# Decoder block on eight cores: another tile order in the projection, later own weights, earlier bias tables and ada_w pieces

### What does this kernel compute?

```python
# x (2, 8192, 1024), 8 heads x 64, blocks of 256 keys, top 3, D_FF 2816
mod = silu(c) @ ada_w + ada_b          # shift1, scale1, gate1, shift2, scale2, gate2
h = rms_norm(x, norm1_g) * (1 + scale1) + shift1
q, k, v, p, g_attn, g_pool = split(h @ w_in)
q, k = rms_norm(heads(q)), rms_norm(heads(k))
attn = moba_attention(q, k, heads(v), rel_bias)      # own block and the 3 best past blocks, T5 bias
pool = (multiscale_pool(p) per group @ pool_w) * pool_scale
merged = sigmoid(g_attn) * (attn @ w_branch_attn) + sigmoid(g_pool) * (pool @ w_branch_pool)
x = x + gate1 * (merged @ w_out)
h2 = rms_norm(x, norm2_g) * (1 + scale2) + shift2
u_g, u_v = split(causal_dwconv(h2 @ w_up, conv_w, conv_b))
x = x + gate2 * ((silu(u_g) * u_v) @ w_down)
```

### What was edited?

The two own tiles of each fourth block no longer come in the order of the sequence: six blocks without own work come first, then one own block and two others in turn, and the halo tiles after 40 tiles. The x tiles are asked for three positions ahead, the first three among the ada_w loads. The six loads of weights that own tiles alone need are made one by one, after the matmuls of every second tile. The bias tables get a third buffer and are loaded two heads ahead of use in place of one; the ada_w pieces are loaded one step before they are added. The durations that the scheduler assumes are others. The diff, cut to its core, with some of the code told in remarks:

```diff
-            ... dur=(0.42 if in_.dtype == F32 else 0.12),        # TR; model only, as the next ones
+            ... dur=(0.42 if in_.dtype == F32 else 0.08),
-            P.op(q, ..., dma=sem, dur=2.0 + nb / 120000.0)        # DMA
+            P.op(q, ..., dma=sem, dur=3.0 + nb / 80000.0)
-            ... dur=0.08 + 8 * fs(out) / 900.0)                   # RECIP
+            ... dur=0.12 + fs(out) / 155.0)
-            ... dur=0.3)    ... dur=0.5)                          # RSQ, its two instructions
+            ... dur=0.22)   ... dur=0.62 + 0.13 * n)
...
+        def xload(pos):
+            if pos < 66:
+                wt = order[pos]
+                DMA('sync', xt[pos % 3], xw_v[wt] if wt < 64 else xh_d[wt - 64], (), [('xt', pos % 3)], 'xt%d' % (pos % 3))
+        blo = [bb_ for bb_ in range(32) if bb_ % 4 != 3]
+        border = blo[:6]
+        for i_ in range(8):
+            border += [4 * i_ + 3, blo[6 + 2 * i_], blo[7 + 2 * i_]]
+        border += blo[22:]
+        ...
+        order = [2 * bb_ + u_ for bb_ in border for u_ in range(2)]
+        order = order[:40] + [64, 65] + order[40:]
-        border = list(range(24)) + [27, 24, 31, 25, 26, 28, 29, 30]
-        order = order[:16] + [64, 65] + order[16:]
         for kt in range(8):
             DMA('sync', adaw[kt % 4], ...)
+            if kt in (3, 4, 5):
+                xload(kt - 3)
...
-        CDMA(Wqp[:, :, 0:512], ..., cast=True, reads=['G1rep'])
-        CDMA(Wqp[:, :, 512:1024], ..., cast=True, reads=['G1rep'])
-        for gq in range(4):
-            CDMA(Wg[:, :, gq * 512:(gq + 1) * 512], ..., cast=True)
+        def w_own(i, after):          # the same six loads, one per call, each also behind the operation `after`
+            ...
         def stageA(pos, wt):
-            DMA('sync', xt[s3], xw_v[wt] if wt < 64 else xh_d[wt - 64], (), [('xt', s3)], 'xt%d' % s3)
...
-        Tnear = [T2b([640], F32, 'Tnear') for _ in range(2)]
+        Tnear = [T2b([640], F32, 'TnearA'), T2b([640], F32, 'TnearB'), Alloc(126, 129)([640], F32, 'TnearC')]
         def p2_near(h):               # the load alone, into Tnear[h % 3]
+        def near_fix(h):              # the STT on the loaded table, before in p2_near
...
         for pos in range(66):
             if pos + 1 < 66:
                 stageA(pos + 1, order[pos + 1])
+            xload(pos + 3)
             stageB(pos, order[pos])
+            if pos % 2 == 0 and pos < 12:
+                w_own(pos // 2, P.last)
...
         # ada_steps: before, step kt loads piece kt and at once multiplies and adds it
+            def step(kt):
+                if kt == 0:
+                    ld(0)
+                    ld(1)
+                else:
+                    acc(kt - 1)
+                    ld(kt + 1)
+            def tail_ld():            # acc(7) and the bias loads; finish() has the matmuls alone
...
                     for j in range(2):
                         p2_q(h + 1, j)
-                    p2_near(h + 1)
+                    p2_near(h + 2)
+                    near_fix(h + 1)
...
-                if gi >= 8 and gi % 6 == 2 and asteps:
+                if gi >= 8 and gi % 6 == 2 and asteps and gi < 68:
                     asteps.pop(0)()
+            while asteps:
+                asteps.pop(0)()
```

More of the change, by code:

```diff
@@ L390, in TR @@
         def TR(out, in_, ident, R, W):
-            P.op('tensor', lambda e: e.transpose(out, in_, ident), R, W, dur=(0.42 if in_.dtype == F32 else 0.12),
+            P.op('tensor', lambda e: e.transpose(out, in_, ident), R, W, dur=(0.42 if in_.dtype == F32 else 0.08),
                  mode=(rk(in_.shape[0]), rk(fs(in_)), in_.dtype == F32, True))
@@ L399, in DMA @@
             nb = fs(out) * out.shape[0] * (4 if out.dtype == F32 else 2)
-            P.op(q, lambda e: e.dma_start(out=out, in_=in_), R, W, dma=sem, dur=2.0 + nb / 120000.0)
+            P.op(q, lambda e: e.dma_start(out=out, in_=in_), R, W, dma=sem, dur=3.0 + nb / 80000.0)
         def TT(eng, out, in0, in1, op, R, W):
@@ L426, in RECIP, with CDMA @@
         def RECIP(out, in_, R, W):
-            P.op('vector', lambda e: e.reciprocal(out, in_), R, W, dur=0.08 + 8 * fs(out) / 900.0)
+            P.op('vector', lambda e: e.reciprocal(out, in_), R, W, dur=0.12 + fs(out) / 155.0)
         crr = [0]
-        def CDMA(out, in_, W, cast=False, reads=()):
+        def CDMA(out, in_, W, cast=False, reads=(), after=None):
             crr[0] += 1
@@ L434, in CDMA @@
             DMA(q, out, in_, reads, W, 'c%d' % crr[0])
+            if after is not None:
+                P.last.deps.append(after)
         def RSQ(out, in_, n, inv, kin, kout):
             P.op('gpsimd', lambda e: e.tensor_scalar(out=out, in0=in_, scalar1=inv, scalar2=EPS, op0=ALU.mult, op1=ALU.add),
-                 [kin], [kout], dur=0.3)
-            P.op('gpsimd', lambda e: e.tensor_tensor(out=out, in0=out, in1=negh[:, 0:n], op=ALU.pow), [kout, 'negh'], [kout], dur=0.5)
+                 [kin], [kout], dur=0.22)
+            P.op('gpsimd', lambda e: e.tensor_tensor(out=out, in0=out, in1=negh[:, 0:n], op=ALU.pow), [kout, 'negh'], [kout], dur=0.62 + 0.13 * n)
         G = Alloc(0, 2.5)
@@ L505, in build_nc @@
         CDMA(adabr[0:1], adab_d[:, 0:2048], ['adabr'])
+        def xload(pos):
[7 more added lines that the diff above has]
+        border += blo[22:]
+        bpos = {}
+        for i_, bb_ in enumerate(border):
+            bpos[bb_] = i_
+        order = [2 * bb_ + u_ for bb_ in border for u_ in range(2)]
+        order = order[:40] + [64, 65] + order[40:]
         for kt in range(8):
             DMA('sync', adaw[kt % 4], adaw_v[kt, :, 0:2048], (), [adak[kt % 4]], 'adaw%d' % (kt % 4))
+            if kt in (3, 4, 5):
+                xload(kt - 3)
             if kt == 0:
@@ L537, in build_nc @@
         STT(G1rep, psum[:, 1024:2048], 1.0, g1r, ALU.add, ALU.mult, [('ps', 2), ('ps', 3), 'g1r'], ['G1rep'])
-        CDMA(Wqp[:, :, 0:512], win_v[:, :, 0:512], [('Wqp', 0)], cast=True, reads=['G1rep'])
-        CDMA(Wqp[:, :, 512:1024], win_v[:, :, 1536:2048], [('Wqp', 1)], cast=True, reads=['G1rep'])
-        for gq in range(4):
-            CDMA(Wg[:, :, gq * 512:(gq + 1) * 512], win_v[:, :, 2048 + gq * 512:2560 + gq * 512], [('Wg', gq)], cast=True)
+        def w_own(i, after):
+            if i == 0:
+                CDMA(Wqp[:, :, 0:512], win_v[:, :, 0:512], [('Wqp', 0)], cast=True, after=after)
+            elif i == 1:
+                CDMA(Wqp[:, :, 512:1024], win_v[:, :, 1536:2048], [('Wqp', 1)], cast=True, after=after)
+            else:
+                g_ = i - 2
+                CDMA(Wg[:, :, g_ * 512:(g_ + 1) * 512], win_v[:, :, 2048 + g_ * 512:2560 + g_ * 512], [('Wg', g_)], cast=True, after=after)
         KS_v = KS.rearrange("(hp two) d t -> (two d) hp t", two=2)
@@ L726, in build_nc @@
         rb31 = T2b([8], F32, 'rb31')
-        Tnear = [T2b([640], F32, 'Tnear') for _ in range(2)]
+        Tnear = [T2b([640], F32, 'TnearA'), T2b([640], F32, 'TnearB'), Alloc(126, 129)([640], F32, 'TnearC')]
+        NK = ['TnearA', 'TnearB', 'TnearC']
         PT = [T2b([4, 256], BF16, 'PT') for _ in range(4)]
@@ L761, in p2_near @@
         def p2_near(h):
-            t = h % 2
-            DMA('sync', Tnear[t], traw_d[:, h, :], (), [('Tnear', t)], 'tn%d' % t)
+            if h < 8:
+                DMA('sync', Tnear[h % 3], traw_d[:, h, :], (), [NK[h % 3]], 'tn%d' % (h % 3))
+        def near_fix(h):
+            t = h % 3
             STT(Tnear[t], Tnear[t], rb31[:, h:h + 1], cmask, ALU.subtract, ALU.add,
-                [('Tnear', t), 'rb31', 'cmask'], [('Tnear', t)])
+                [NK[t], 'rb31', 'cmask'], [NK[t]])
         def p2_k(h, j):
@@ L865, in build_nc @@
         gq = []
-        late = []
+        late = None
+        vdone = False
+        fin_ = set()
         stageA(0, order[0])
@@ L881, in build_nc, with ready @@
                 if wt < 64 and wt % 2 == 1:
-                    done = bpos[wt // 2]
-            if done == 15:
+                    done = wt // 2
+                    fin_.add(done)
+            def ready(key, *bl):
+                if done in bl and key not in fin_ and all(b_ in fin_ for b_ in bl):
+                    fin_.add(key)
+                    return True
+                return False
+            if ready('h0', *range(16)):
                 kmean_half(0)
-                p2_k(0, 0)
-                p2_k(0, 1)
+            for j_ in range(3):
+                if ready(('k', j_), *range(8 * j_, 8 * j_ + 8)):
+                    p2_k(0, j_)
+            if ready('q0', 3, 7, 11, 15):
                 p2_q(0, 0)
[L888 to L895, removed]
             for _ in range(3 if len(gq) > 6 else 2):
@@ L898, in build_nc @@
                     gq.pop(0)()
-            if done == 28:
-                assert not gq
+            if ready('v', *range(24), 27, 31):
+                p2_vones(0)
+                for j_ in range(3):
+                    p2_v(0, j_)
+                p2_q(0, 1)
```

(36 more changed lines are left out.)

### What did one profiled run look like?

One profiled execution on the slowest core, in us unless ns is written; L12 is line 12 of the kernel. 1 busy time (PEld: TensorE's weight loads), 2 busy tenths in 40 slices (PEclk: granted clock), 3 DMA queues, 4 the chain that ended last, 5 costly groups with the idle time before them and its releaser, 6 DMA issues.

```text
span 2079.9 us, 39728 instructions; the slowest of 8 cores (2050.1 to 2079.9 us)
## 1 busy us (share of the span) xinstructions
PE 1823.9 (88%) x13700; PEld 1214.4 (58%) x13700; DVE 1108.0 (53%) x1486; ACT 1081.3 (52%) x1395; POOL 646.4 (31%) x609
## 2 busy tenths in 40 slices
PE   7669989988998788887788898998985999999998
PEld 3234545445554576665656676774432888888444
DVE  1445454455545555444444445333784788888322
ACT  1344444444444687685758697893322666666000
POOL 2555565666656000000000000002765444443000
PEclk9767888789999898998899898998997999999999
DMA  9944243244254422405150202222558643441332
GB/s 254 191 107 112 72 116 101 85 120 119 90 126 109 100 77 49 108 27 135 33 141 4 50 4 51 36 47 71 178 160 169 87 41 33 42 42 12 101 107 97
DMA packets 245741, 187.49 MB, mean 90 GB/s; under 512 B 158293, under 2 KB 211925, under 8 KB 244457
## 3 DMA queue, kind: packets, MB, share of 16 engines
q1 hardware_dynamic: 186378, 154.93, 26.9%
q0 software_dynamic: 59168, 30.02, 11.8%
HBM read 170.77 MB, written 44.12 MB: 103 GB/s over the span
## 4 chain that ended last, share of the span: by engine, by line
PE 72%; DMA 6%; issue 5%; ACT 5%; POOL 5%; DVE 4%; SPq 2%; DVEq 0%; ACTq 0%; POOLq 0%
PE psum L387 70%; ACT arena L395 4%; POOL arena L439 3%; PE psum L391 2%; DMA arena<-xw 2%; SPq L400 2%; POOL arena L403 2%; DVE arena L403 2%; DMA arena<-traw 2%; DMA arena<-ada_w 1%; DMA arena<-w_in 1%; ACT arena L419 1%; DVE arena L414 1%; DVE psum L403 1%; DVE arena L592 1%
## 5 line engine op out<-in xcount | busy, mean ns | idle before, releaser
L387 PE MATMUL psum<-arena 128*128 128x256 bf16 (+7 forms) x12572 | 1735.3, 298 | 163.4 <-ACT arena L395 65.8
L387 PEld LDWEIGHTS psum<-arena 128*128 128x128 bf16 (+3 forms) x12572 | 1141.4, 101 | 745.0 <-issue 391.3
L395 ACT ACTIVATE arena<-psum 128x1024 bf16<-128x1024 f32 (+2 forms) x731 | 639.2, 957 | 414.6 <-PE psum L387 360.3
L403 POOL TENSOR_TENSOR arena<-arena 128x1024 bf16<-128x1024 f32 (+3 forms) x211 | 343.4, 1636 | 327.5 <-ACT arena L395 142.4
L403 DVE TENSOR_TENSOR arena<-psum,arena 128x512 f32<-128x512 f32 (+6 forms) x245 | 151.6, 636 | 306.1 <-PE psum L387 152.6
L414 DVE SCALAR_TENSOR_TENSOR arena<-psum,arena 128x512 f32<-128x512 f32 (+1 forms) x354 | 266.0, 753 | 84.2 <-PE psum L387 58.0
L414 DVE SCALAR_TENSOR_TENSOR arena<-arena 128x1024 f32<-128x1024 f32 (+3 forms) x137 | 214.5, 1571 | 140.4 <-POOL arena L403 63.4
L395 ACT ACTIVATE arena<-psum,arena 128x512 f32<-128x512 f32 (+4 forms) x220 | 162.0, 737 | 139.4 <-PE psum L387 137.5
L395 ACT ACTIVATE arena<-arena 128x512 bf16<-128x512 f32 (+2 forms) x174 | 143.7, 826 | 122.7 <-DVE arena L403 61.6
L400 POOL DMA_DIRECT2D arena<-wba x1 | 0.8, 774 | 646.7 <-PE psum L387 646.7
L439 POOL TENSOR_TENSOR arena<-arena 128x1 f32<-128x1 f32 (+1 forms) x148 | 185.5, 1257 | 17.1 <-POOL arena L437 0.8
(11 more groups left out here) (24 smaller groups left out, 150.6 us busy)
## 6 DMA issues: line engine op xcount, KB each, us to landing
arena<-xw SPq DMA_DIRECT2D x80, 512.0 KB, 3.9
arena<-ada_w SPq DMA_DIRECT2D x32, 512.0 KB, 4.8
arena<-wup POOLq DMA_DIRECT2D x44, 256.0 KB, 5.1
arena<-ada_w SPq DMA_DIRECT2D x8, 1024.0 KB, 11.4
arena<-w_in POOLq DMA_DIRECT2D x8, 1024.0 KB, 36.9
VS<-arena SPq DMA_DIRECT2D x32, 256.0 KB, 2.6
KS<-arena SPq DMA_DIRECT2D x32, 256.0 KB, 2.6
SGS<-arena SPq DMA_DIRECT2D x8, 1024.0 KB, 7.0
```

The costliest lines, as they stand in the source:

```text
L387: P.op('tensor', lambda e: e.matmul(out, lhsT=lhsT, rhs=rhs, start=start, stop=stop), R, W, dur=d, mode=(rk(lhsT.shape[0]), rk(fs(lhsT)), ...
L395: P.op('scalar', lambda e: e.activation(out=out, in_=in_, func=func, **kw), R, W, dur=edur('scalar', fs(in_)) + (0.1 if 'accum_out' in kw ...
L403: P.op(eng, lambda e: e.tensor_tensor(out=out, in0=in0, in1=in1, op=op), R, W, dur=edur(eng, fs(out)))
```

### What were the times without the change?

| | |
|---|---|
| median of 3 runs | 2075.26 us |
| the profiled execution: its time, its span | 2081.6 us, 2079.9 us |
| spans of the cores in it | 2050.1 to 2079.9 us |
| busy, share of the span: TensorE, VectorE, ScalarE, GpSimd | 88%, 53%, 52%, 31% |
| chain of waits: TensorE, DMA, issue, ScalarE, GpSimd, VectorE, SyncE's queue | 72%, 6%, 5%, 5%, 5%, 4%, 2% |
| median from issue to landing: x tile, ada_w piece of 512 KB, w_in piece | 3.9, 4.8, 36.9 us |

### What happened to the run time?

New time over old: 0.9451, so faster.

The kernel after takes 1962.37 us, median of 4 runs (1960.16 to 1964.01), against 2075.67 us for the kernel before in the same comparison. The ratio is 0.9451, 95% interval 0.9434 to 0.9467: 113 us less. In some executions of any of these kernels the cores of one half of the chip (0 to 3, or 4 to 7) show a lower granted clock and the time is some per cent longer; the medians here leave these out, but in a milder form it holds for cores 4 to 7 in the projection of the profile before (clock 0.87, against 0.92 on cores 0 to 3), so that cores 0 to 3 are the fairer base.

A forecast was written before the change was run, and what follows sets the result against it. The prediction took TensorE to set the pace where the change acts, its idle or lowered-clock time being what can be won. 2075 - 55 (attention) - 20 (start) = 2000 us, range 1965 to 2040 us.

The forecast's parts named there:

- The later tiles: Later projection tiles: work per tile is unchanged, so they should gain or lose little; no term in the sum.
- The start: Projection from 34 to 121 us: own-tile weights spread over the first twelve tiles return 20 of TensorE's 43 us.
- Attention: Heads 1 to 4: earlier bias tables and ada_w pieces return 55 of 57 us of waits in the chain.
- The sum: Whole kernel: 2075 less 55 from attention and 20 from the start gives 2000 us.
- The other side: Plain tiles in front leave TensorE about 25 us more idle, attention returns only 15: 2085 us; slower had chance 0.04.

### Why the direction was right and the size was not

The forecast was 2000 us; the time is 1962.4. The main cause of the gain is the order of the instructions that the new assumed durations make, and the forecast gave it no term. With these durations alone, on the kernel before, the time was 1986.3 us; with all of the change but the durations it was 2030.4 us. The two gains, 89 and 45 us, come to more than the 113 of the whole, because either alone already takes 30 to 33 us off attention.

**The later tiles.** The prediction said that work per tile is unchanged, so the later projection tiles should gain or lose little; this is the step that failed. The work is unchanged, but TensorE takes its instructions in a fixed order, and that order was laid out for a GpSimd root of 0.5 us, which takes 1.69. TensorE came to instructions whose input was not ready, or whose PSUM bank (where a matmul puts its result) was still being read: from 121 to 600 us it waited 50.3 us, as a mean of the cores, for the VectorE product that applies the root to the keys and queries, and 24.2 us after the change. On cores 0 to 3 its idle time over the whole projection fell from 133.0 to 82.7 us. Its busy time fell too, from 539.8 to 523.1 us, at a granted clock of 0.92 before and 0.96 after. The Trainium skill ("TensorE: Matmul & The Clock Gate", "What's actually happening") says that "the default state is throttled, and activity releases the throttle"; the trace agrees so far as on these cores clock and busy share rose together (0.80 to 0.86 of the projection), and no run here changed the one without the other. It is not all that sets the clock: on cores 4 to 7 before, the clock was lower (0.87) at a higher busy share (0.83) than on cores 0 to 3.

**The start.** The prediction counted 20 us from asking later for the weights that only own tiles need (those whose queries and gates the core computes). In the first 121 us TensorE's idle time fell from 47.6 to 30.2 us as a mean of the cores, so the size was about right, but that is in part luck: with the weights asked for together again, and all else as after, 35.5 us were idle, so the later weights give 5 of the 17 us. With the new durations alone 41.8 us were idle. What the x tiles asked for earlier give was not tried alone. That this lead would reach the end by itself was wrong: with the whole change but the durations it was there at 121 us (32.7 us idle), and yet the projection ended at 673.2 us on cores 0 to 3, against 672.9 before. Only in the new instruction order does the rest of the change keep it: 627.1 us with the durations alone, 605.8 with all, 21 us. The later weights are only a part of these 21: asked for together again, they cost 4 us on these cores. The old tile order cost 8 us.

**Attention.** The prediction counted 55 of the 57 us that the chain of waits held for bias tables, ada_w pieces and SyncE's queue; the stage gave 26.7, and 49 us of those entries are still in the chain. It had also compared heads of 89 and 101 us that carry ada_w with a stretch of 74 us that doesn't; taken from the mask transposes of one head to those of the next, the heads without ada_w took 83 and 89 us before on core 0, and they too became shorter, by 5 and 6 us. The mechanism held for the tables, whose waits on VectorE went from 12 to 20 us on the cores to none. What a table cost TensorE is seen once a head before. On core 0 VectorE waits for the table, and behind it stands the copy that frees a PSUM bank; TensorE waits for that copy until 859.29 us (kernel before; start, us, instruction, wait before it):

```profile
856.98 2.08 DVE L414 SCALAR_TENSOR_TENSOR arena<-arena 128x640 f32<-128x640 f32 x2 [4.36 <-DMA arena<-traw]
858.98 0.17 DVE L421 COPY arena<-psum 128x16 f32<-128x16 f32 x1
```

```profile
859.29 3.00 PE L387 MATMUL psum<-arena 128*128 128x256 bf16 x13 [4.58 <-DVE arena L421]
```

Such waits of TensorE for copies took 17.5 us of attention before, as a mean of the cores, 0.6 after, 2.7 with all of the change but the durations, and 0.6 with the durations alone, although VectorE then still waited 12 to 18 us for the tables. So either half of the change takes the same waits away, which fits that their gains in attention don't add up. Part of the gain turned into waits of TensorE for exponentials, 50.5 us before and 61.9 after. TensorE's busy time in attention fell by 16 us, at a granted clock of 0.92 before and 0.95 after.

The mis-sized part is ada_w: asking for a piece one step ahead did not take its wait away, 30.5 to 34.1 us on the cores before and 33.1 to 43.0 after. SyncE's timeline of the kernel after on core 0 (start, us, instruction) shows one case, and the line of VectorE's timeline behind it the addition that needed the piece:

```profile
783.29 0.48 SPq L400 DMA_DIRECT2D arena<-traw  x1
783.92 12.74 SPq L400 DMA_DIRECT2D arena<-VS  x4
796.81 11.53 SPq L400 DMA_DIRECT2D arena<-ada_w  x4
```

```profile
802.41 1.28 DVE L414 SCALAR_TENSOR_TENSOR arena<-arena 128x1024 f32<-128x1024 f32 x1 [6.86 <-DMA arena<-ada_w]
```

The piece was asked for at 796.81 us, behind four loads of values that took SyncE's stream 12.7 us, and VectorE, whose order had the addition there, stood idle for 6.86 us. Asked for one step ahead in the program is not asked for early when other loads stand before it in the queue. With the new durations alone, and tables and pieces asked for as before, VectorE waited only 6 to 15 us for ada_w on the cores, and attention took 609.1 us; the assumed transfer time alone gave 6 to 10 us and 610.8.

**The sum.** Predicted were 55 us from attention and 20 from the start. The stages measured 26.7 from attention, 76 from the projection and 10.2 from the stages behind the branches, less 2.8 in the branches. The 76 us are the mean of 67 on cores 0 to 3 and 85 on cores 4 to 7, whose clock was lower before. The 10.2 us come with the durations too: 9.2 with them alone, none with the rest of the change alone. The root's and the transpose's together gave 9.6 us there, the root's alone none, the transfers' alone 6.2. By which wait they come stays open.

**The other side.** The forecast's way to a slower kernel had twelve tiles at the front that are not the core's own leave TensorE 25 us more idle, while attention's waits turn into waits for exponentials and return only 15 us. The front did not suffer. The other half came in part: TensorE waits 11 us longer for exponentials, and attention returned 26.7 us, less than half of the 55.

### What carries over to other kernels?

Where a scheduler or a hand fixes the order of in-order engines, its assumed durations are part of the kernel; here two of them, a root 1.2 us too short and a transpose 0.04 us longer than the new value, were worth 50 us in the projection. A comparison with the profile's times by form finds the root. It does not find every value that helps: the new transfer time, 9.6 us for 512 KB, is longer than the 3.9 to 4.8 us that the pages before and after show in the median for x tiles and ada_w pieces, and yet alone it took 29 us off attention. So a new value is to be tried in the kernel, whether or not it comes closer to the profile. A lead won at the start of a stage is worth what the rest of the stage lets through, so ask what paces that rest before counting it. A transfer asked for earlier in the program comes earlier only if nothing stands before it in its queue.

### What did the runs show of the hardware?

A GpSimd power of 128x8 elements took 1.69 us and one of 128x1 elements 0.72 us, so that by these two sizes each further column cost 0.14 us. The w_in pieces of 1 MB, cast on the way and issued by GpSimd, took 36.9 us in the median when most were asked for together, and 17.7 us when they were spread. The Trainium skill ("DMA: Bandwidth & Descriptors", "Anatomy of one DMA — SWDGE (gpsimd) path") fits one such transfer by 2.0 us and its bytes over 436 GB/s; an estimate from that page would be 4.4 us by the 1 MB written, or 6.8 us by the 2 MB read. The trace is far above it: here it is three to eight times that, in a start where several transfers shared the DMA engines and their mean busy share was 0.85 to 1.11. No run here has such a transfer by itself.
